# Turned index keys through the other PSUM pair and ScalarE, with the two halves of the query side by side

**Profiler page.** How to read it: one execution, slowest core, us unless ns; L and a number is a source line. 1 busy time by engine, 2 the same in 40 slices (tenths; PEclk the granted TensorE clock), 3 DMA queues, 4 the chain that set the end, 5 groups by cost and what they waited for, 6 DMA issues and landing times.

```text
span 2972.7 us, 50269 instructions; the slowest of 8 cores (2929.9 to 2972.7 us)
## 1 busy us (share of the span) xinstructions
PE 2397.1 (81%) x16140; PEld 1221.0 (41%) x16140; DVE 1719.5 (58%) x3126; ACT 1213.0 (41%) x1840; POOL 640.1 (22%) x1088
## 2 busy tenths in 40 slices
PE   5884534667777789999998688887897885999999
PEld 3442322444455544444443233343443333444444
DVE  2556666787776543455457366565665663445546
ACT  2543359777787644211214233332432345221120
POOL 2652233322323320000002123222222224000000
PEclk9995555768898899999999799998999996999999
DMA  6212220333344372112200535336346325221102
GB/s 130 83 38 76 65 43 1 58 58 58 58 72 76 69 180 44 29 29 37 35 1 17 117 114 146 98 105 143 102 105 145 116 93 86 37 35 29 29 15 117
DMA packets 114907, 214.80 MB, mean 72 GB/s; under 512 B 8832, under 2 KB 47232, under 8 KB 114656
## 3 DMA queue, kind: packets, MB, share of 16 engines
q0 software_dynamic: 57536, 98.36, 19.5%
q1 hardware_dynamic: 57120, 113.23, 11.8%
HBM read 252.37 MB, written 49.17 MB: 101 GB/s over the span
## 4 chain that ended last, share of the span: by engine, by line
PE 60%; DVE 14%; issue 10%; ACT 7%; POOL 4%; DMA 4%; DVEq 1%; POOLq 0%; ACTq 0%; SPq 0%
PE psall L1376 16%; PE psall L1398 15%; PE psall L1680 5%; PE psall L1666 4%; PE psall L1769 3%; PE psall L1315 2%; ACT junk L946 2%; PE psall L743 2%; DVE QK L1918 2%; DVE t L1915 2%; DVE junk L1116 1%; PE psall L720 1%; DVE t L1916 1%; PE psall L1746 1%; PE psall L721 1%
## 5 line engine op out<-in xcount | busy, mean ns | idle before, releaser
L1398 PE MATMUL psall<-W,U 128*128 128x512 bf16 (+1 forms) x2176 | 476.2, 379 | 0.0
L1376 PE MATMUL psall<-HQ,W 128*128 128x512 bf16 (+1 forms) x2560 | 464.9, 344 | 11.2 <-DMA W<-w_mlp_in 11.2
L1424 ACT ACTIVATE R<-psall 128x512 bf16<-128x512 f32 (+1 forms) x320 | 160.3, 521 | 668.5 <-PE psall L1376 668.5
L1454 DVE TENSOR_TENSOR x<-x,psall 128x512 f32<-128x512 f32 (+1 forms) x544 | 371.8, 687 | 89.7 <-PE psall L1398 87.1
L1444 DVE TENSOR_TENSOR U<-R 128x512 bf16<-128x512 bf16 (+1 forms) x320 | 115.4, 377 | 367.5 <-ACT R L1424 367.5
L1376 PEld LDWEIGHTS psall<-HQ,W 128*128 128x128 bf16 x2560 | 217.5, 98 | 262.1 <-issue 23.6
L1398 PEld LDWEIGHTS psall<-W,U 128*128 128x128 bf16 (+1 forms) x2176 | 211.5, 99 | 252.3 <-issue 7.2
L1116 DVE TENSOR_SCALAR_CACHE_REDUCE junk<-acc,b_mid 128x640 bf16<-128x640 f32 (+6 forms) x168 | 236.8, 1409 | 21.3 <-POOL b_mid L991 7.9
L946 ACT ACTIVATE junk<-acc,b_mid 128x768 bf16<-128x768 f32 (+6 forms) x168 | 229.4, 1366 | 33.4 <-POOL b_mid L1001 23.9
L743 PE MATMUL psall<-Vall,pT 128*128 128x128 bf16 x1088 | 122.7, 230 | 74.5 <-ACT pT L912 55.9
L912 ACT ACTIVATE pT<-psall 128x1024 bf16<-128x1024 f32 (+1 forms) x144 | 140.0, 976 | 74.2 <-PE psall L723 37.6
(11 more groups left out here) (277 smaller groups left out, 4012.2 us busy)
## 6 DMA issues: line engine op xcount, KB each, us to landing
stb<-st_in SPq DMA_DIRECT2D x64, 512.0 KB, 4.7
r_s<-stb SPq DMA_DIRECT2D x64, 512.0 KB, 3.3
W<-w_mlp_in POOLq DMA_DIRECT2D x16, 1024.0 KB, 13.0
W<-w_mlp_out POOLq DMA_DIRECT2D x16, 1024.0 KB, 8.3
xs<-x_p SPq DMA_DIRECT2D x16, 512.0 KB, 4.2
x<-x_p SPq DMA_DIRECT2D x16, 512.0 KB, 8.8
RT<-rot SPq DMA_DIRECT2D x16, 512.0 KB, 5.2
y_p<-x SPq DMA_DIRECT2D x16, 512.0 KB, 2.6
```

What stands on the lines that cost most here:

```text
L1376: last = pe.matmul(k.ps[u % 4][:, 0:n], lhsT=k.W1[fg % 3][:, kc, ffc * 128:(ffc + 1) * 128], rhs=k.HQ[:, kc, t0:t0 + n], start=(kc == 0), ...
L1398: last = pe.matmul(k.ps[4 + u % 4][0:n, :], lhsT=k.U[fg % 2][:, j, cols(c)], rhs=k.W2[fg % 3][:, j, half * 512:(half + 1) * 512], start=(j ...
L1424: act.activation(out=k.R[u % 2][:, 0:n], in_=k.ps[u % 4][:, 0:n], func=AF.Relu).then_inc(*E.u_r.up(l, fg, ffc, ti))
L1454: v.tensor_tensor(out=half_of(k, c, half), in0=half_of(k, c, half), in1=k.ps[4 + u % 4][0:rows(c), :], op=ALU.add).then_inc(*E.y_res.up(l, ...
```

**Timings so far.**

| | before |
|---|---|
| median of 3 runs | 2971.76 us (2969.14 to 3097.05) |
| profiled execution, own time | 2973.78 us |
| its span, slowest core (core 2) | 2972.7 us |
| spans of the 8 cores | 2929.9 to 2972.7 us |
| mean granted clock of TensorE | 0.887 to 0.895 |
| busy: TensorE | 2397.1 us (81%) |
| busy: VectorE | 1719.5 us (58%) |
| busy: ScalarE | 1213.0 us (41%) |
| busy: GpSimd | 640.1 us (22%) |

**Computes.**

```python
idx = jnp.einsum('thd,sd->ths', qi.astype(F32), ki.astype(F32))       # 4 heads of 64
score = jnp.einsum('th,ths->ts', wi.astype(F32), jax.nn.relu(idx))
score = jnp.where(causal, score, -jnp.inf)
_, sel = lax.top_k(score, topk)                                       # topk = 256
```

**Patch.** The turned keys (`i1`) become units of the L ring, placed first in their slot, and ScalarE copies them to SBUF. They no longer pass through the pair 6-7. The matmuls of `i2` have both parts of the queries side by side as 32 columns, one per chunk of keys (17 in all), each written to PSUM without accumulation, over banks 6 and 7; VectorE adds the two halves with a reduction of 544 elements to 272, and that operation releases the pair. Relu with weights and the sum over heads follow from SBUF, new tokens included as the 17th chunk. The tile `onat` gets a third buffer.

```diff
@@ l_front, x_end: order of the units
+    out = [("i1", b) for b in seq_at(gs, IDX_AT + 1)]
+    out += [("s1", j) for j in range(3) if gs == TURN_AT + j // 2]
...
-    return [("i1", b) for b in seq_at(gs, IDX_AT + 1)] + [("k1b", b) for b in seq_at(gs, KV_AT, KV_STEP)]
+    return [("k1b", b) for b in seq_at(gs, KV_AT, KV_STEP)]
@@ TensorE
-    def index_turn(b):
-        x_free(("i1", b))
+    def index_turn(b, bank):
         pe.wait_ge(*E.s_lo(b))
         for c in range(16):
-            last = pe.transpose(k.ps[6 + c // 8].bitcast(BF16)[:, (c % 8) * 128:(c % 8 + 1) * 128], k.IB2[b % 2][:, c, :], k.identb[:])
-        last.then_inc(*E.x_ps.up("i1", b))
+            last = pe.transpose(k.ps[bank + c // 8].bitcast(BF16)[:, (c % 8) * 128:(c % 8 + 1) * 128], k.IB2[b % 2][:, c, :], k.identb[:])
+        last.then_inc(*E.l_ps.up("i1", b))
 
     def index_score(b):
         x_free(("i2", b))
-        pe.wait_ge(*E.x_dv("i1", b))
+        pe.wait_ge(*E.l_ev("i1", b))
         for c in range(17):
-            n = 128 if c < 16 else NS
             lh = k.ITK[b % 2][:, c, :] if c < 16 else k.NTK[:]
-            for part in range(2):
-                last = pe.matmul(k.ps[6][0:n, c * 16:c * 16 + 16], lhsT=lh, rhs=k.QS[:, part, :, 4 * b:4 * b + 4], start=(part == 0), stop=(part == 1))
+            last = pe.matmul(k.ps[6 + c // 16][:, c % 16 * 32:c % 16 * 32 + 32], lhsT=lh, rhs=k.QS[:, :, :, 4 * b:4 * b + 4], start=True, stop=True)
         last.then_inc(*E.x_ps.up("i2", b))
@@ ScalarE, step
+        elif u[0] == "i1":
+            b = u[1]
+            if b >= 2:
+                act.wait_ge(*E.x_ps("i2", b - 2))
+            act.copy(out=k.ITK[b % 2][:].rearrange("p c t -> p (c t)"), in_=k.psall[:, bank * 512:(bank + 2) * 512].bitcast(BF16)).then_inc(*E.l_ev.up(*u))
@@ VectorE
-    def index_evac(b):
-        v.wait_ge(*E.x_ps("i1", b))
-        if b >= 2:
-            v.wait_ge(*E.x_ps("i2", b - 2))
-        v.tensor_copy(out=k.ITK[b % 2][:].rearrange("p c t -> p (c t)"), in_=k.psall[:, 6 * 512:8 * 512].bitcast(BF16)).then_inc(*E.x_dv.up("i1", b))
...
     def index_sum(b):
         v.wait_ge(*E.x_ps("i2", b))
         if b:
-            v.wait_ge(*E.x_dv("i2", b - 1))
-        v.scalar_tensor_tensor(out=k.tmpI[:].rearrange("p c h t -> p c (h t)"), in0=k.ps[6][:, 0:256].rearrange("p (c x) -> p c x", c=16),
-                               scalar=0.0, in1=k.WB[:, b, :].unsqueeze(1).to_broadcast([128, 16, 16]), op0=ALU.max, op1=ALU.mult).then_inc(*ch.up())
-        v.scalar_tensor_tensor(out=k.tmpN[0:NS].rearrange("p h t -> p (h t)"), in0=k.ps[6][0:NS, 256:272], scalar=0.0,
-                               in1=k.WB[0:NS, b, :], op0=ALU.max, op1=ALU.mult).then_inc(*ch.up())
+            v.wait_ge(*E.s_is(b - 1))
+        pi = k.psall[:, 6 * 512:6 * 512 + 17 * 32].rearrange("p (c l x) -> p c l x", l=2, x=16)
+        tmp = k.tmpI[:].rearrange("p c h t -> p c (h t)")
+        v.tensor_reduce(out=tmp, in_=pi.rearrange("p c l x -> p c x l"), axis=AX.X, op=ALU.add).then_inc(*E.x_dv.up("i2", b))
+        v.wait_ge(*E.x_dv("i2", b))
+        v.scalar_tensor_tensor(out=tmp, in0=tmp, scalar=0.0, in1=k.WB[:, b, :].unsqueeze(1).to_broadcast([128, 17, 16]),
+                               op0=ALU.max, op1=ALU.mult).then_inc(*ch.up())
         v.wait_ge(*ch.now())
-        v.tensor_reduce(out=k.ISa[:, :, b, :], in_=k.tmpI[:].rearrange("p c h t -> p c t h"), axis=AX.X, op=ALU.add)
-        v.tensor_reduce(out=k.ISn[:, b, :], in_=k.tmpN[0:NS].rearrange("p h t -> p t h"), axis=AX.X, op=ALU.add).then_inc(*E.x_dv.up("i2", b))
+        v.tensor_reduce(out=k.ISa[:, :, b, :], in_=k.tmpI[:].rearrange("p c h t -> p c t h"), axis=AX.X, op=ALU.add).then_inc(*E.s_is.up(b))
@@ buffers
-    k.onat = a.ring("onat", 2, [128, 4, 128], BF16)
+    k.onat = a.ring("onat", 3, [128, 4, 128], BF16)
```

More of the change, by code:

```diff
@@ L628, in l_front @@
 def l_front(gs):
-    out = [("s1", j) for j in range(3) if gs == TURN_AT + j // 2]
+    out = [("i1", b) for b in seq_at(gs, IDX_AT + 1)]
+    out += [("s1", j) for j in range(3) if gs == TURN_AT + j // 2]
     out += [("mt",)] if gs == SMASK_AT + 1 else []
@@ L730, in turn @@
         for r in range(4):
-            last = pe.transpose(pb[:, r * 128:(r + 1) * 128], k.onat[BGPOS[b, g] % 2][:, r, :], k.identb[:])
+            last = pe.transpose(pb[:, r * 128:(r + 1) * 128], k.onat[BGPOS[b, g] % 3][:, r, :], k.identb[:])
         last.then_inc(*E.l_ps.up(*u))
@@ L779, in s_turn @@
         else:
-            pe.wait_ge(*E.x_dv("i2", NSEQ - 1))
+            pe.wait_ge(*E.s_is(NSEQ - 1))
             for i in range(8):
@@ L829, in step @@
             logits(u)
+        elif u[0] == "i1":
+            index_turn(u[1], bank)
         elif u[0] == "k1a":
@@ L872, in attn_pe @@
         for u in x_end(gs):
[L873 to L877, removed]
+            x_free(u)
+            k_turn(u[1], 8, 6).then_inc(*E.x_ps.up(*u))
     for b in PAIRS[NPH - 1]:
@@ L955, in index_high @@
         if b >= 2:
-            act.wait_ge(*E.x_ps("i1", b - 2))
+            act.wait_ge(*E.l_ps("i1", b - 2))
         act.copy(out=k.IB2[b % 2][:, :, 0:64], in_=k.IG[b % 2][:]).then_inc(*E.s_hi.up(b))
@@ L1053, in attn_pool @@
         if gs == TURN_AT:
-            g.wait_ge(*E.x_dv("i2", NSEQ - 1))
+            g.wait_ge(*E.x_ps("i2", NSEQ - 1))
             gather_k(0)
@@ L1153, in norm @@
         v.reciprocal(out=k.b_rec[:], in_=k.ps[5][:, 0:4]).then_inc(*ch.up())
-        if i >= 2:
-            v.wait_ge(*E.l_ps("t", *BG[i - 2]))
+        if i >= 3:
+            v.wait_ge(*E.l_ps("t", *BG[i - 3]))
         v.wait_ge(*ch.now())
-        v.tensor_tensor(out=k.onat[i % 2][:], in0=k.ps[4].rearrange("p (r d) -> p r d", r=4),
+        v.tensor_tensor(out=k.onat[i % 3][:], in0=k.ps[4].rearrange("p (r d) -> p r d", r=4),
                         in1=k.b_rec[:].unsqueeze(2).to_broadcast([128, 4, 128]), op=ALU.mult).then_inc(*E.on.up(b, g))
@@ L1189, in query_evac @@
         v.tensor_copy(out=k.QS[:].rearrange("p l h t -> p (l h t)"), in_=pb[:, 0:8 * NS])
-        v.tensor_copy(out=k.NTK[:], in_=pb[:, 8 * NS:9 * NS]).then_inc(*E.s_qs.up(1))
+        v.memset(k.NTK[:, NS:128], 0.0)
+        v.tensor_copy(out=k.NTK[:, 0:NS], in_=pb[:, 8 * NS:9 * NS]).then_inc(*E.s_qs.up(1))
     def index_low(b):
@@ L1204, in index_sum @@
         if b:
-            v.wait_ge(*E.x_dv("i2", b - 1))
-        v.scalar_tensor_tensor(out=k.tmpI[:].rearrange("p c h t -> p c (h t)"), in0=k.ps[6][:, 0:256].rearrange("p (c x) -> p c x", c=16),
-                               scalar=0.0, in1=k.WB[:, b, :].unsqueeze(1).to_broadcast([128, 16, 16]), op0=ALU.max, op1=ALU.mult).then_inc(*ch.up())
-        v.scalar_tensor_tensor(out=k.tmpN[0:NS].rearrange("p h t -> p (h t)"), in0=k.ps[6][0:NS, 256:272], scalar=0.0,
-                               in1=k.WB[0:NS, b, :], op0=ALU.max, op1=ALU.mult).then_inc(*ch.up())
+            v.wait_ge(*E.s_is(b - 1))
[5 more added lines that the diff above has]
+                               op0=ALU.max, op1=ALU.mult).then_inc(*ch.up())
         v.wait_ge(*ch.now())
-        v.tensor_reduce(out=k.ISa[:, :, b, :], in_=k.tmpI[:].rearrange("p c h t -> p c t h"), axis=AX.X, op=ALU.add)
-        v.tensor_reduce(out=k.ISn[:, b, :], in_=k.tmpN[0:NS].rearrange("p h t -> p t h"), axis=AX.X, op=ALU.add).then_inc(*E.x_dv.up("i2", b))
+        v.tensor_reduce(out=k.ISa[:, :, b, :], in_=k.tmpI[:].rearrange("p c h t -> p c t h"), axis=AX.X, op=ALU.add).then_inc(*E.s_is.up(b))
         if b == NSEQ - 1:
-            v.wait_ge(*E.x_dv("i2", b))
-            v.tensor_tensor(out=k.ISn[:], in0=k.ISn[:], in1=k.C("newvalid")[0:NS, :].rearrange("p (b t) -> p b t", t=4),
+            v.wait_ge(*E.s_is(b))
+            v.tensor_tensor(out=k.ISn[:], in0=k.ISa[0:NS, 16, :, :], in1=k.C("newvalid")[0:NS, :].rearrange("p (b t) -> p b t", t=4),
                             op=ALU.add).then_inc(*E.s_nv.up(0))
@@ L1269, in attn_dve @@
         for u in x_end(gs):
-            index_evac(u[1]) if u[0] == "i1" else k_evac(u[1])
+            k_evac(u[1])
         if gs == SRANGE_AT:
@@ L2037, in layout @@
     k.qiT = a.take("qiT", [128, 2, T], BF16)
-    k.ISa = a.take("ISa", [128, 16, 16, 4], F32)
+    k.ISa = a.take("ISa", [128, 17, 16, 4], F32)
     k.Wo = nc.alloc_sbuf_tensor_at("Wo", [128, 8, D], BF16, offset=late)
@@ L2063, in layout @@
     k.QS = a.take("QS", [128, 2, 4, NS], BF16)
-    k.NTK = a.take("NTK", [128, NS], BF16)
-    k.tmpI = a.take("tmpI", [128, 16, 4, 4], F32)
-    k.tmpN = a.take("tmpN", [128, 4, 4], F32)
+    k.NTK = a.take("NTK", [128, 128], BF16)
+    k.tmpI = a.take("tmpI", [128, 17, 4, 4], F32)
     k.MB = a.take("MB", [128, 16, NS], BF16)
@@ L2290, in sample_events @@
     E.s_lo = Event(nc, "s_lo", bs)
+    E.s_is = Event(nc, "s_is", bs)
     E.s_cnt = Event(nc, "s_cnt", range(NBIS))
```

**Effect.** New time over old: 0.9861, so faster.

| | before | after |
|---|---|---|
| median | 2972.61 us (4 runs) | 2929.29 us (4 runs) |
| ratio | 1 | 0.9861, 95% interval 0.9837 to 0.9886 |
| profiled execution, own time | 2973.78 us | 2926.38 us |
| its span, slowest core | 2972.7 us (core 2) | 2925.3 us (core 1) |
| mean of the 8 spans, same execution | 2947.4 us | 2905.1 us |

The kernel became 43 us faster. The first and the last of the sixteen sums over heads enclose fifteen whole slots, and every core went through them in 120.7 to 122.4 us before and in 86.1 to 86.2 us after: a slot fell from 8.13 to 5.75 us. This is the view of one tile, the summed index scores, on core 1 after the change; the last two times of a row are the first and the last start.

A forecast was written before the change was run, and what follows sets the result against it. No engine but a ring through one PSUM pair was taken to bound the sixteen slots. About 80 us of VectorE work plus 13 to 20 us of waits gave back 25 to 38 us: 2941 us, range 2925 to 2962.

The forecast's parts named there:

- the ring through banks 6 and 7: Index scoring slots, 266 to 394 us: turn, VectorE copy, scoring and sum through one PSUM pair set about 8 us each.
- the copy costs 1.85 us on ScalarE: Copy of turned keys in each scoring slot: 1.85 us instead of VectorE's 1.22, 29.6 us onto 87 us free.
- almost a slot of slack: Turned index keys, moved to the other PSUM pair, would have nearly one slot of time before being scored.
- the extra addition of 544 elements: VectorE adding the two halves of the index scores: 0.7 to 1.1 us, taken from 0.60 us for 256 elements.
- VectorE's longer sums: VectorE's sums of index scores grow by about 13 us in all, while two small operations on new tokens fall away.
- 13 to 20 us of VectorE's waits: Sixteen scoring slots: of VectorE's 38 us of waits, some 13 to 20 us would remain.
- the forecast 5.8 to 6.6: Time of one index scoring slot after the change: 5.8 to 6.6 us, from about 8 us.
- 80 us of work: VectorE's work in the sixteen scoring slots falls from 86 to about 80 us, 5.0 us per slot.
- the 25 to 38 us that were stated: Time the sixteen index scoring slots give back, passing to the kernel's end: 25 to 38 us.
- half as many matmuls: Index scoring on TensorE: half the matmuls give back perhaps 0.5 us of 1.2 per slot.
- The feared way to 2995 us: Scoring slots: ScalarE's copy ahead of score evacuations and VectorE's longer sums add 23 us; slower by over 2% given 0.02.

**Why the prediction was right, and where it was off.**

The main cause of the measured gain: turn and copy of the index keys left the chain through the one PSUM pair. The turn now comes at the start of the slot, and the copy is made in the middle of it by ScalarE, which had room, so that VectorE no longer copies and then stands still until the scoring is done. The fifteen slots fell from 121.9 to 86.2 us, and moving turn and copy alone, with the old matmuls and the old sums, already gave 86.1 us.

The pieces, each by the time of the fifteen slots:

| turn through | copy | matmuls | fifteen slots |
|---|---|---|---|
| pair 6-7 (before) | VectorE, last in the slot | 34 of 16 columns | 121.9 us |
| pair 6-7 | ScalarE, last | 34 of 16 | 125.1 us |
| pair 6-7 | VectorE, last | 17 of 32 | 117.0 us |
| L ring | VectorE, last | 17 of 32 | 111.8 us |
| L ring | ScalarE, last | 17 of 32 | 96.5 us |
| L ring | VectorE, early | 17 of 32 | 96.0 us |
| L ring (the change) | ScalarE, early | 17 of 32 | 86.2 us |
| L ring | ScalarE, early | 34 of 16 | 86.1 us |

The L ring is the bank pairs 0-1 and 2-3 in turn, the other ones that TensorE writes to; "last" and "early" are the place of the copy in its engine's slot. The other pair, with the turn at the start of the slot, is by itself worth 5.2 us (117.0 to 111.8), another engine alone in the old pair costs 3.2. With the turn in the other pair, another engine gives 15.3 us (111.8 to 96.5), an early place 15.8 (111.8 to 96.0), and both together 25.6 (to 86.2).

- The prediction said that the ring through banks 6 and 7 sets a slot and no engine does. Right for the kernel before. With only the copy's engine changed VectorE's work in the stretch fell by 17.7 us and the slots grew by 3.2 us in all. The Trainium skill (Perfetto Trace Analysis, "Identifying the Most-Contended Engine") takes the engine with the highest occupancy as the one to improve first. Here, where that engine was 68% busy, unloading it alone gained nothing in the stage. By the Trainium skill (Perfetto Trace Analysis, "Optimization Strategy") a gap that repeats on the engine that should be saturated can mean that there is not enough buffer space for the next tile. The traces agree in part: with the turned keys in another PSUM pair and the copy still last on VectorE, VectorE's wait for the turn went from 4.9 us to nothing, but its larger wait, for the scoring, only from 17.0 to 15.4 us, and it took the copy's early place to bring that one to 0.8 us.
- It said that the copy costs 1.85 us on ScalarE instead of 1.22 and that this engine has room. Right: 1.87 us, and ScalarE is busy 65.3 of 86.2 us. The Trainium skill (VectorE: DVE Perf Modes, the section on the TRN2 errata) gives ScalarE 172 cycles and one per element from PSUM at 1.2 GHz, which would be an estimate of 1.85 us for 2048 elements; the trace agrees.
- It said that the copy gets almost a slot of slack. This step was right in its direction and wrong in its size. In the changed kernel the turn ends 3.0 us before its scoring, half a slot (2.0 us before the change), and the copy only 0.13 to 1.18 us before it, 0.8 in the mean of sixteen slots on core 1 (0.26 before the change); TensorE still waits 12.8 us in all for the copy. What counted is the copy's place in its engine's order: putting VectorE's copy early in the slot rather than last saved 15.8 us, and putting ScalarE's copy last rather than early cost 10.3 us, with the same operations on the same engines.
- It sized the extra addition of 544 elements at 0.7 to 1.1 us and VectorE's longer sums at 13 us in all. The addition took 0.72 us. The new sums cost VectorE 8.9 us of work in fifteen slots (74.4 us busy against 65.5 with the old matmuls and sums and all else alike), 0.6 us a slot or 9.5 us over sixteen. This term was too large by 3.5 us.
- It left 13 to 20 us of VectorE's waits. Measured in fifteen slots: 39.5 us fell to 11.8, or 12.6 us over sixteen. With these two terms a slot takes 5.75 us, just under the forecast 5.8 to 6.6. The ends of the forecast do not follow from its own terms: 80 us of work and 13 to 20 us of waits are 5.8 to 6.25 us a slot, not up to 6.6, and give back 28 to 35 us of the 128, not 25 to 38. The stage, with the entry to it and the way to the first bisection step of the sample, gave back 37.7 us (152.8 to 115.1; the entry took 12.3 us before and 12.9 after), at the upper end of the 25 to 38 us that were stated.
- It credited half as many matmuls with about 0.5 us a slot. This step failed. The scoring did become 0.6 us shorter, but VectorE's sums became 0.6 us longer with it. Alone the new form was worth 4.9 us over fifteen slots, 0.3 a slot; behind the moved turn it was worth nothing (86.2 against 86.1 us). With the old form there the chain that ended last runs through TensorE, ScalarE and the gathers and names no line of VectorE; with the new form VectorE's lines are 34 to 42% of it and TensorE's 12 to 16%. The form took work from one limit and put it on another. What short scoring with the old short sums would give was not tried.
- The feared way to 2995 us, ScalarE's longer copy ahead of the prompt score's evacuation, did not come. The wait that it names is there: TensorE's scoring waits 19.3 us in all for those evacuations (before, a wait of 14.7 us for them stood ahead of the turn). But VectorE has other work meanwhile, and its own wait for the scoring is 9.8 us, less than the 26.3 and 11.7 us that it waited for scoring and turn before.
- The time, 2929.3 us against 2941 forecast and a range of 2925 to 2962, is 12 us lower. The chosen middle of the stage's gain (31 us) against the measured 37.7 is 7 of them. The other 5 us lie outside the stage and stay open: per core, the mean went from 2952.3 us (21 executions of before) to 2907.4 us (4 executions), 44.9 us, 7 more than the stage gave. In the profiles the longest difference outside is in the retention layer's projections and what lies between them (736.1 us before, 729.8 after, means of the cores), whose code the change does not touch, and the other kernels of this study have 731.4 to 735.4 us there. The third buffer of `onat` was not tried by itself; the attention slots behind the stage took 651.5 us before and 650.6 after, so it moved nothing that shows.

**What to carry to other kernels.**

When an engine's wait comes right behind its own operation (copy, wait for the matmul on it, go on), ask for another buffer and another place in the order before asking for a faster operation or another engine: the same copy cost 10 to 16 us more or less over fifteen slots by its place alone. Relieve the busiest engine only after the chain is cut; here that was worth nothing before (+3.2 us) and 10 us after (96.0 to 86.2; 15 with the copy last, 111.8 to 96.5). Cut one part of a compound change at a time: half of this one, the new matmul form, brought nothing to the stage once the other half was in. And look at which engines the last chain runs through in both kernels: two equal times can hide two different limits.

**What the runs showed that was not expected.**

- The gather of the next index keys has come near to being a limit. In the changed kernel GpSimd starts issuing one at 306.19 us and ScalarE's wait for it ends at 310.74, some 4.5 us for 512 KB, against a slot of 5.75 us:

```profile
301.05 1.22 DVE L1197 TENSOR_TENSOR IB<-IG,IB 128x1024 bf16<-128x1024 f32 x1
...
304.86 0.45 POOL L999 TENSOR_SCALAR b_st<-b_cnt,b_wh 128x1 f32<-128x1 f32 x1 [4.68 <-ACT junk L948]
...
306.19 1.03 POOL L1024 DMA_INDIRECT IG<-cache_i,IDX  x1 [0.33 <-issue]
...
310.74 1.04 ACT L959 CAST IB<-IG 128x1024 bf16<-128x1024 f32 x1 [1.95 <-DMA IG<-cache_i,IDX]
```

ScalarE's waits for gathers grew from 3.4 us (before) to 9.9 us, and to 27.6 us with VectorE's copy put early. They are 5% of the chain that ended last in three cores of the changed kernel and not named in it in five, but 5 to 27% with the old matmuls. In the slot above the buffer was free at 302.27 us, when VectorE had made the low half of its keys, 3.9 us before the issue (0.97 to 4.53 us over the fourteen gathers): GpSimd first takes its step of the bisection, and that waits for ScalarE's count until 304.86 us. So the place of the gather in GpSimd's order is worth a try before a third buffer; neither was tried.
- TensorE's granted clock in the fifteen slots rose from 0.52 to 0.64 (means of the cores): sixteen transposes take 1.87 us at the lower level (1.2 GHz) and 1.05 us where the higher (2.4 GHz) was granted, as at 303.53 us above. All sixteen turns together became only 2.4 us shorter by it (29.0 to 26.6 us). With the same 0.60 the fifteen slots took 86.1 us (only turn and copy moved, old matmuls) and 111.8 us (VectorE copying last), so the clock does not set the stage. Why it rose is not shown: TensorE was busy 50% of the stretch before and 53% after, and only 41% in the run of 111.8 us.
- A program's slowest core says less than all eight. Over the runs of before the slowest core's span scattered by 7.0 us and the mean of the cores by 2.6 us (one standard deviation each), while one stage read on all eight cores agrees within 1.7 us between them.
